# Four modulation tiles moved to gate blocks, and half of the rotated copies moved to VectorE, in a two-layer diffusion backbone

### Which function is being tuned?

```python
m_lat = (jax.nn.silu(c) @ mod_w[layer] + mod_b[layer])[:, None, :]
m_ctx = (jax.nn.silu(c_ctx) @ mod_w[layer] + mod_b[layer])[None, None, :]
sh1, sc1, g1, sh2, sc2, g2 = jnp.split(m_lat, 6, axis=-1)
u = rms_norm(h, norm_mix_w[layer]) * (1.0 + sc1) + sh1
z = (u @ w_in).astype(jnp.float32)          # gq, gk, gv, gg, ga, mq, mk, mv, mo, mg
gq, gk = apply_rope(gq, *rope_gla), apply_rope(gk, *rope_gla)   # GLA: 4 heads of 64
mq, mk = apply_rope(mq, *rope_ml), apply_rope(mk, *rope_ml)     # mLSTM: 4 heads of 128
# apply_rope: concat([x1 * cos - x2 * sin, x1 * sin + x2 * cos])
# then bidirectional chunked GLA and mLSTM, gates silu(gg), sigmoid(mo), out projection
```

### Which lines change?

Value blocks 0 to 3 no longer carry a modulation tile; the later blocks carry the tiles in the same order, and the gate blocks n = 14, 16, 18 and 20 carry two each. For the four GLA query and key blocks (n = 1 to 4) ScalarE copies the first two of the four 32-row pieces of `xs`, and VectorE the other two, ahead of its rotation.

```diff
--- before.py
+++ after.py
@@ -92,11 +92,27 @@
 V_N = V_CCOL + 2 * KT
 
 
+def s_feat(n):
+
+    return n if n < N_FIRST else n + N_V
+
+
+TWO_MODS = [s_feat(n) for n in (14, 16, 18, 20)]
+
+
+def mods_of(s):
+
+    if S_V <= s < S_V + 4:
+        return []
+    first = s if s < S_V else s - 4 + sum(x < s for x in TWO_MODS)
+    return range(first, first + 1 + (s in TWO_MODS))
+
+
 def load_order():
 
     order = [("w", s) for s in range(N_START)] + [("m", MOD_FIRST + s) for s in range(N_START)]
     for s in range(N_START, S_DOWN0):
-        order += [("w", s)] + ([("m", MOD_FIRST + s)] if s < S_OUT0 else
+        order += [("w", s)] + ([("m", MOD_FIRST + x) for x in mods_of(s)] if s < S_OUT0 else
                                [("m", MOD_FIRST + s - 4)] if S_OUT0 <= s - 4 < S_MIX else [])
     order += [("u", n) for n in range(N_UP)]
     for b in range(FT):
@@ -116,11 +132,6 @@
 
 def raw_index(s):
     return PLACE["w", s]
-
-
-def s_feat(n):
-
-    return n if n < N_FIRST else n + N_V
 
 
 def steps_in(first, steps, slots, i):
@@ -1377,9 +1388,10 @@
                     act.activation(dst[:, CTX], cx, ACT.Copy, scale=q_scale(n)).then_inc(*own.one(cx_took))
                     if n >= 2:
                         act.wait_ge(xs_used.sem, n - 1)
-                    for a in range(0, P, half):
+                    mine = P // 2 if n <= 4 else P
+                    for a in range(0, mine, half):
                         b = a ^ half
-                        last = a + half == P
+                        last = a + half == mine
                         act.activation(xs[a:a + half, :], lat[b:b + half, :], ACT.Copy)\
                            .then_inc(*own.one(in_act_took if last else act_own))
                 else:
@@ -2072,7 +2084,8 @@
                        .then_inc(*own.one(mod_done if col == 0 else pre_ready))
 
             def modulate(s, i):
-                modulation(MOD_FIRST + s, c_both, left, (1, 0))
+                for x in mods_of(s) if s < S_OUT0 else (s,):
+                    modulation(MOD_FIRST + x, c_both, left, (1, 0))
 
             def take_mod(a, b):
 
@@ -2381,6 +2394,9 @@
                 dve.wait_ge(*own.last())
                 dst = (gqk[:, n - 1, :] if n <= 4 else mqk[:, n - 5, :])[:, LAT]
                 cos, sin = (0, 1) if n <= 4 else (2, 3)
+                half = GLA_DK // 2
+                for a in range(P // 2, P, half) if n <= 4 else ():
+                    dve.tensor_copy(xs[a:a + half, :], lat_bank(n)[a ^ half:(a ^ half) + half, :]).then_inc(*own.one(dve_own))
                 dve.wait_ge(in_act_took.sem, n + 1)
                 dve.scalar_tensor_tensor(out=dst, in0=lat_bank(n), scalar=q_scale(n), in1=rope[:, cos, :],
                                          op0=ALU.mult, op1=ALU.mult).then_inc(*own.one(in_dve_took))
```

### Where does the old version spend its time?

One profiled execution on the slowest core, in us unless ns is written; L12 is line 12 of the kernel. 1 busy time (PEld: TensorE's weight loads), 2 busy tenths in 40 slices (PEclk: granted clock), 3 DMA queues, 4 the chain that ended last, 5 costly groups with the idle time before them and its releaser, 6 DMA issues.

```text
span 1688.6 us, 27407 instructions
## 1 busy us (share of the span) xinstructions
PE 1642.8 (97%) x10094; PEld 1451.7 (86%) x10094; DVE 1128.0 (67%) x1807; ACT 898.9 (53%) x1529; POOL 674.4 (40%) x494
## 2 busy tenths in 40 slices
PE   8999999998999999999999999999999999999997
PEld 5777888887899999999888889987668989998886
DVE  4678866667978888888657664145773778886113
ACT  5682435776565556665333453214883557776332
POOL 1233225453234444443443533342005266665444
PEclk9999999999999999999999999999999999999998
DMA  9423224343212223233733333364214123223221
GB/s 360 152 87 125 77 76 150 102 142 123 76 59 76 94 91 103 88 98 111 279 129 120 125 113 125 125 220 151 86 58 149 51 89 110 98 100 106 94 94 63
DMA packets 71240, 197.43 MB, mean 117 GB/s; under 512 B 6322, under 2 KB 27186, under 8 KB 69826
## 3 DMA queue, kind: packets, MB, share of 16 engines
q1 hardware_dynamic: 49268, 177.29, 30.1%
q10 hardware_dynamic: 21840, 18.40, 3.7%
HBM read 187.22 MB, written 8.45 MB: 116 GB/s over the span
## 4 chain that ended last, share of the span: by engine, by line
PE 68%; DVE 15%; ACT 5%; issue 2%; DMA 2%; POOL 2%; ACTq 0%; DVEq 0%; SPq 0%; POOLq 0%
PE ps L3824 19%; PE ps L3959 7%; PE ps L3319 6%; PE ps L4027 6%; PE ps L3446 5%; PE ps L3332 4%; PE ps L3956 3%; PE ps L3318 2%; PE ps L3774 2%; DMA raw<-in_weights 2%; PE ps L4127 2%; PE ps L4140 2%; PE ps L4106 2%; PE ps L3897 2%; PE ps L3452 1%
## 5 line engine op out<-in xcount | busy, mean ns | idle before, releaser
L895 POOL TENSOR_TENSOR wsp<-raw,wsp 128x512 fp32r<-128x512 f32 x220 | 326.6, 1505 | 691.4 <-ACT wsp L1048 691.0
L1048 ACT ACTIVATE wsp<-raw 128x1024 fp32r<-128x1024 f32 x110 | 116.7, 1061 | 169.5 <-PE ps L3319 84.2
L3959 PE MATMUL ps<-hsp,wsp 128*128 128x512 f32 x456 | 154.6, 391 | 0.0
L3824 PE MATMUL ps<-T,wun 128*128 128x384 f32 (+1 forms) x792 | 148.6, 340 | 3.9 <-DVE ps L2225 3.1
L3824 PEld LDWEIGHTS ps<-T,wun 128*128 128x128 f32 x792 | 141.4, 190 | 4.6 <-issue 4.5
L3332 PE MATMUL ps<-wsp,u 128*128 128x512 f32 x576 | 133.2, 391 | 2.6 <-POOL wsp L895 1.3
L3332 PEld LDWEIGHTS ps<-wsp,u 128*128 128x128 f32 x576 | 107.5, 188 | 28.0 <-POOL wsp L895 2.3
L3319 PE MATMUL ps<-u,wsp 128*128 128x512 f32 (+1 forms) x384 | 125.3, 362 | 0.0
L3446 PE MATMUL ps<-u,wsp 128*128 128x512 f32 x384 | 122.8, 402 | 0.0
L3956 PE MATMUL ps<-hsp,wsp 128*128 128x256 f32 x432 | 119.8, 281 | 2.6 <-DVE hsp L2821 2.1
L4027 PE MATMUL ps<-hsp,wsp 128*128 128x512 f32 x480 | 110.9, 390 | 1.8 <-POOL wsp L895 1.8
(11 more groups left out here) (412 smaller groups left out, 3866.8 us busy)
## 6 DMA issues: line engine op xcount, KB each, us to landing
raw<-in_weights SPq DMA_DIRECT2D x281, 512.0 KB, 3.3
nab<-in_nabias ACTq DMA_DIRECT2D x32, 256.0 KB, 2.7
start_w<-in_start SPq DMA_DIRECT2D x6, 1024.0 KB, 19.8
hidden_scratch<-hid0a SPq DMA_DIRECT2D x16, 384.0 KB, 4.7
hid0a<-hidden_scratch SPq DMA_DIRECT2D x5, 768.0 KB, 6.8
h<-in_x SPq DMA_DIRECT2D x4, 768.0 KB, 7.8
mD<-rows_scratch ACTq DMA_DIRECT2D x12, 256.0 KB, 3.9
mqs<-rows_scratch ACTq DMA_DIRECT2D x12, 256.0 KB, 4.8
```

The lines of the kernel that those rows point to most:

```text
L895: pool.tensor_tensor(w[:, 1, half], raw[:, raw_index(s) % 4, half], w[:, 0, half].bitcast(F32), ALU.subtract)\
L1048: act.activation(split_of(s)[:, 0, :], raw[:, raw_s % 4, :], ACT.Copy).then_inc(*own.one(hi_ready))
L3824: mm = pe.matmul(out, UNIT[x][:, wp, tile(i)], operand[:, i, xp, 0:out.shape[-1]], start=(start and i == 0 and a == 0), stop=(i == KH - 1 ...
L3959: mm = pe.matmul(lat_of(layer, g, mm_), w, hsp[:, kk, xp, LAT], start=one, stop=last, skip_group_check=True)
```

### How long did it take before?

| | before |
|---|---|
| time, median of 3 | 1694.23 us |
| time of the profiled execution | 1690.38 us |
| its span | 1688.6 us |
| TensorE busy | 1642.8 us (97%) |
| VectorE busy | 1128.0 us (67%) |
| ScalarE busy | 898.9 us (53%) |
| GpSimd busy | 674.4 us (40%) |
| mean granted clock of TensorE | 0.991 |

### Faster or slower?

New time over old: 1.0128, so slower.

| | before | after |
|---|---|---|
| time, median | 1693.49 us (4 runs, 1692.0 to 1694.25) | 1714.32 us (4 runs, 1713.87 to 1715.54) |
| ratio | | 1.0128 (95% interval 1.0114 to 1.0142) |
| time of the profiled execution | 1690.38 us | 1714.21 us |
| its span | 1688.6 us | 1712.4 us |
| TensorE busy | 1642.8 us (97%) | 1650.1 us (96%) |

What follows compares the result with a forecast made beforehand. TensorE, busy for 97% of the span, was taken as the bound, so only its waits mattered. 1694.2 us less 6 us gained plus 11 us lost made about 1699 us, range 1689 to 1708 us.

Steps and rivals of the forecast that it cites:

- the change makes the kernel slower: Whole kernel: about 1699 us against 1694.2 us; chance of slower by over 0.2% 0.57, within 0.2% 0.24.
- the forecast stall: ScalarE's weight split at 318 us: a load landing in 3.3 us starts it near 323 us, some 4 us later.
- six stalls, blocks 14 to 19, of 2 to 4 us: Gate blocks: ScalarE stalls 2 to 4 us at each, its weights waiting for a ring buffer whose tile is modulated late.
- 11 us lost by TensorE over these stalls: Gate blocks: estimated TensorE loss over the six ScalarE stalls, 11 us in all.
- The hidden share: Gate blocks: part of ScalarE's 2 to 4 us stalls is hidden behind projection steps, leaving TensorE 11 us lost.
- 6 us gained up to the first GLA step: Up to 160 us: shorter TensorE waits at 66.4, 115 and 160 us, plus 1 to 2 us for smaller waits.
- The part of the copies: Block 1: ScalarE's two pieces are done 1.2 us sooner, and TensorE's 1.69 us wait at 66.4 us mostly goes.
- the strongest way to the other side: Gate blocks: ScalarE's idle time swallows most stalls, 3 us lost, ending at 1690 us; faster by over 0.2% had chance 0.19.

### Why was the prediction right on the direction and wrong on the size?

**Foreseen: the change makes the kernel slower, as the weights of block n + 2 wait in the ring of four buffers for a tile that is modulated only when block n is done.** Right, and it is the main cause of the loss: with nothing but that wait put into the kernel before, the time rose from 1692.96 to 1715.48 us, and with the tiles modulated one block earlier in the changed kernel it fell from 1714.32 to 1698.92 us. At block 16 the forecast stall was some 4 us, and it measured 4.20 us.

**Foreseen: six stalls, blocks 14 to 19, of 2 to 4 us.** There were seven, of 2.4 to 5.4 us, 26.9 us in all. The one left out was at block 13, and it was the longest, 5.40 us. Block 14's second tile moves every later item of the ring by one place, so already the weights loaded behind it take the buffer of block 13's tile. The count has to start at the first load behind the extra tile, not at the first block that carries two.

**Foreseen: 11 us lost by TensorE over these stalls.** This is the step that failed. From the eviction of block 13 to the output projection the changed kernel needed 160.81 us instead of 130.93 us, 29.9 us more. The hidden share was taken about right (some 18 us of stalls were to cost 11 us, and 26.9 us cost 15.1 us); the stalls were taken too few and too short, and two terms were missing:
- *The stalls.* TensorE waited 17.2 us instead of 2.1 us for ScalarE's copy of the scaled keys and for the scores that need ScalarE's exponentials: 15.1 us more, behind 26.9 us of stalls, where the forecast had 11 us behind six stalls of 2 to 4 us. Three of the stalls (5.40, 3.37 and 4.52 us, at blocks 13, 15 and 19) cost TensorE 1.6 us at most until the next eviction. The other four (4.29, 4.20, 2.75 and 2.41 us, 13.7 us in all) went through: TensorE waited 4.13, 5.65, 1.70 and 2.93 us, 14.4 us in all, for the copy behind them.
- *Clock.* The sum had idle time alone. With the long waits the granted clock fell (means of 0.55, 0.68 and 0.59 over 8 us), and the same matmuls took 9.4 us more of busy time at a mean of 0.92 instead of 0.99. This term was missing although the profile before had shown its like: 2.22 us of idle at 160 us, and then 32 matmuls in 1.62 us that take 1.10 us in the changed kernel.
- *The doubled modulation itself.* It was left out. At block 20 two modulations held VectorE for 8.4 us ahead of an operation that TensorE waited 5.45 us for; with that pair modulated one block earlier as well, the time fell by another 4.2 us, to 1694.70 us.

These three make 15.1 + 9.4 + 5.5 = 30.0 us of the 29.9 us; the remaining waits cancel. With the late loads alone put into the kernel before, the same stretch took 25.1 us longer, 18.9 us of idle and 6.2 us of clock, so that already this part was more than double the forecast.

**Foreseen: 6 us gained up to the first GLA step.** Too much for that point: the step came 3.6 us earlier, 0.5 us of which the traces already show ahead of the first moved operation. The waits near 66, 115 and 160 us shrank by 0.9, 0.9 and 1.4 us. As the last of them was short, the clock no longer dipped behind it, and by block 13 the gain was 5.2 us; this effect of the clock was not in the forecast, and it brings the number near by luck. The part of the copies is the step that missed: a new wait of 0.78 us for VectorE's rotation at 71 us took back what they had gained at 66 us, and with the copies alone the kernel took 1692.93 us against 1692.96 us.

**Foreseen as the strongest way to the other side: ScalarE's idle time between its units swallows most of the stalls.** It swallowed less than half: 15.1 us of the 26.9 us of stalls reached TensorE. ScalarE was idle for about a quarter of this stretch in the kernel before, but only at three of the seven blocks did a stall cost TensorE little.

In sum: 5.2 us gained, 29.9 us lost in the gate blocks, and about 1 us given back later make 23.8 us by the spans of the two profiled executions. By the medians of the timed runs it is 20.8 us, as the profiled execution of the kernel before was 3.1 us below its median.

### What carries over to other kernels?

In a ring of k buffers with one fixed order, an item that is inserted changes the predecessor, k places back, of everything behind it. Before moving work of another engine in such an order, write down for each load which release it waits for and whether that release comes ahead of the moment at which the load is wanted; if it comes at that same moment, the whole latency of a load (3.3 us here) is put into an in-order engine's path. And where TensorE is the bound, count an idle time of it with what the clock takes behind it: here 9.4 us of clock came on top of 20.5 us of idle.

### What did the runs show of the hardware that was not expected?

- With TensorE's waits of 4.13, 5.65 and 5.45 us the granted clock fell to the half rate for most of 8 us (means of 0.55, 0.68 and 0.59). It also fell with a wait of 2.93 us (0.79 over 8 us) and, in the kernel before, with one of 2.22 us (0.91 over 20 us). After 1.69 us at 66 us it stayed at 1.00.
- The modulation, one operation with two inputs of 128x1024, takes 1.22 us with GpSimd idle, also beside a DMA that is busy for 61% of the time, and 1.80 us with GpSimd at work and no DMA; the longest took 2.28 us. One that ran beside 1.13 us of GpSimd work still took 1.21 us.
